# A four-stage hybrid decoder trunk: the first three units of layer 0 on unnormalised halves, setup in another order, and small transfers issued by the weights' queue

## What was changed

It does five things. The norm of layer 0 no longer stands ahead of units 0 to 2: their activations are `x * mix_norm` without the reciprocal root, split into `first_hi` (ScalarE) and `first_lo` (VectorE); the sums of squares and the spread run on TensorE between tiles of units 0 and 1, and the reciprocal root, copied to `rsb`, is multiplied into the results of the three units as VectorE takes them out. The two first weight units are requested ahead of x. The setup of the S5 states on ScalarE and VectorE stands in another order, and the turns stand behind units 2 and 3. GpSimd makes the powers by doubling and requests its parameters earlier. The transfers of `uu` (`states_in`) and of `ys` (`outputs_out`, but the last block's) are issued by SyncE, the weights' queue, whose loop over units is unrolled, in both layers.

```diff
 # SyncE
+            for u in range(2):
+                sp.dma_start(raw[u][:, :], W[u, :, :]).then_inc(raw_landed[u], 16)
             for m in range(DK):
-                sp.dma_start(hs[:, m, :], xT[:, m, :]).then_inc(x_landed, 16)
...
+                sp.dma_start(hs[:, m, :], xT[:, m, :]).then_inc(x_landed[m // 4], 16)
+            sp.dma_start(raw[2][:, :], W[2, :, :]).then_inc(raw_landed[2], 16)
+            def states_in(l):
+                sp.wait_ge(u_out, 64 * (l + 1))
+                for j in range(L):
+                    sp.dma_start(uu[j * GC:(j + 1) * GC, :, :],
+                                 u_d[:, :, j, :].rearrange("g h c -> h g c")).then_inc(u_in, 16)
+            def outputs_out(l, b):
+                sp.wait_ge(ys_ready, l * NB + b + 1)
+                for j in range(L):
+                    sp.dma_start(y_d[b * GB:(b + 1) * GB, :, j, :].rearrange("g h c -> h g c"),
+                                 ys[j * GC:(j + 1) * GC, b % 2, :, :]).then_inc(y_out[b % 2], 16)
+            for u in range(RING, UNITS):
+                for l in range(LAYERS):
+                    k = u - mix_u[l]
+                    if k == MT + 5:
+                        states_in(l)
+                    b, part = divmod(k - 12, 3)
+                    if part == 0 and 0 <= b < NB - 1:
+                        outputs_out(l, b)
                 s, n = use(u)
                 sp.wait_ge(lo_ready[s], n)
 # GpSimd
-            for k in range(2, L + 1):
-                product(apr[:, k, :], api[:, k, :], apr[:, k - 1, :], api[:, k - 1, :], apr[:, 1, :], api[:, 1, :])
+            n = 1
+            while n < L:
+                ar, ai = apr[:, 1:n + 1, :], api[:, 1:n + 1, :]
+                br, bi = (x[:, n, :].unsqueeze(1).to_broadcast([P, n, SP2]) for x in (apr, api))
...
+                n *= 2
 # ScalarE
+                    for m in range(DK):
+                        act.wait_ge(x_landed[m // 4], 64)
+                        a.activation(first_hi[m][:, :], hs[:, m, :], ACT.Copy, scale=col("mix_norm", 0, m))\
+                            .then_inc(first_hi_ready, 1)
+                        if m < 4:
+                            square(0, m)
+                    split_hi(2)
                 act.wait_ge(ss_ready, i + 1)
...
+                if i == 0:
+                    act.wait_ge(spread_ready, 1)
+                    a.activation(halves(rsb[:, :]), spread(0), ACT.Copy).then_inc(rsb_ready, 1)
                 for m in range(DK):
+                    if i == 0 and m == 2:
+                        split_hi(3)
...
-                    if k == 4:
-                        act.wait_ge(u_out, 64 * (l + 1))
-                        for j in range(L):
-                            act.dma_start(uu[j * GC:(j + 1) * GC, :, :],
-                                          u_d[:, :, j, :].rearrange("g h c -> h g c")).then_inc(u_in, 16)
...
-                        act.wait_ge(ys_ready, n + 1)
-                        for j in range(L):
-                            act.dma_start(y_d[b * GB:(b + 1) * GB, :, j, :].rearrange("g h c -> h g c"),
-                                          ys[j * GC:(j + 1) * GC, b % 2, :, :]).then_inc(y_out[b % 2], 16)
 # VectorE
+            def first_halves():
+                def low(m):
+                    dve.wait_ge(first_hi_ready, m + 1)
+                    v.scalar_tensor_tensor(out=first_lo[m][:, :], in0=hs[:, m, :], scalar=col("mix_norm", 0, m),
+                                           in1=first_hi[m][:, :].bitcast(F32), op0=ALU.mult, op1=ALU.subtract)\
+                        .then_inc(first_lo_ready, 1)
+                dve.wait_ge(x_landed[0], 64)
+                for m in range(4):
+                    low(m)
+                    dve.wait_ge(x_landed[1], 64)
+                    tt(hn[:, 4 + m, :], hs[:, 4 + m, :], hs[:, 4 + m, :], ALU.mult).then_inc(sq_ready, 1)
+                for m in range(4, DK):
+                    low(m)
+                split_lo(2)
+            def first_out(k):
+                arrived(k)
+                dve.wait_ge(rsb_ready, 1)
+                sums = side[:, 2:4, 0:TH] if k == 2 else acc[:, k, :, 0:TH]
+                tt(uperm[:, k, :, :].rearrange("p j (b c) -> p b c j", b=2), sums.rearrange("p b (c j) -> p b c j", j=L),
+                   rsb[:, :].rearrange("p (b c j) -> p b c j", b=2, j=L), ALU.mult).then_inc(acc_free[k % 2], 1)
...
+                    if i == 0 and m == 2:
+                        first_out(0)
+                        first_out(1)
+                        split_lo(3)
                 if i < 3:
                     lower(DK - 1)
+                if i == 0:
+                    first_out(2)
...
-            mixer(0, (turns, softplus))
+            mixer(0, {2: turns, 3: more_turns, 4: softplus})
 # TensorE, first_units
+                    if start and k == 4:
+                        for m in range(DK):
+                            add_squares(0, m)
+                    if start and k == 6:
+                        spread_inverse(0)
 # TensorE, mixer
-                first_units(u0, xl_at_norm(2 * l))
-                for k in range(2, U_IN):
+                first_units(u0, xl_at_norm(2 * l), l == 0)
+                if l == 0:
+                    unit(2, [(j, 0, first_hi[j], first_lo[j], j == 0, j == DK - 1) for j in range(DK)],
+                         sums=(side[:, 2:4, :],))
+                for k in range(2 if l else 3, U_IN):
```

More of the change, by code:

```diff
@@ L176, in build @@
         dt1 = place("dt1", [P, GB * P], at=f)
+        f = [start + 4 * 15 * T, start + 4 * 24 * T]
+        first_hi = [place(f"first_hi{m}", [P, T], F32R, at=f) for m in range(DK)]
+        first_lo = [place("first_lo7", [P, T], F32R, at=f)]
         LR = shared(4 * (14 * T + T + 3 + 8))
@@ L199, in build @@
                "rden", "t1", "t2", "t3")}
+        f = [LR()[0] + 4 * 3 * T, LR()[0] + 4 * 8 * T]
+        first_lo = [place(f"first_lo{m}", [P, T], F32R, at=f) for m in range(5)] + first_lo
+        f = [LR()[0] + 4 * 12 * T, LR()[0] + 4 * 14 * T]
+        first_lo[5:5] = [place(f"first_lo{m}", [P, T], F32R, at=f) for m in (5, 6)]
         UU = shared(4 * GROUPS * NC)
@@ L204, in build @@
         yt = place("yt", [P, MT, L, NC], at=UU())
+        ys_at = cursor[0]
         ys = place("ys", [P, 2, GB, NC])
+        rsb = place("rsb", [P, T], at=[ys_at, cursor[0]])
         rs = place("rs", [P, T], at=[LR()[0] + 4 * 8 * T, LR()[1]])
@@ L305, in build @@
         acc_free = [sem(f"acc_free{i}") for i in range(2)]
-        x_landed, small_landed = sem("x_landed"), sem("small_landed")
+        x_landed, small_landed = [sem("x_landed0"), sem("x_landed1")], sem("small_landed")
+        first_hi_ready, first_lo_ready, rsb_ready = sem("first_hi_ready"), sem("first_lo_ready"), sem("rsb_ready")
         const_ready = sem("const_ready")
@@ L333, in build @@
             sem(n) for n in ("lg_done", "ex_ready", "d_ready", "mask_ready", "pos_done", "slot_ready", "table_ready"))
-        zero_set, zeroed, tok_done, hn_tok_ready, hs_tok_ready, scattered, gm_landed = (
-            sem(n) for n in ("zero_set", "zeroed", "tok_done", "hn_tok_ready", "hs_tok_ready", "scattered", "gm_landed"))
+        zeroed, tok_done, hn_tok_ready, hs_tok_ready, scattered = (
+            sem(n) for n in ("zeroed", "tok_done", "hn_tok_ready", "hs_tok_ready", "scattered"))
         unit_landed = [sem(f"unit_landed{i}") for i in range(RAWS)]
@@ L382, in spread @@
             w = 2 * quarter(i)
+            if i == 0:
+                return side[:, 0:2, w // 2:w // 2 + w]
             return acc[:, 0, 1, 0:2 * w].rearrange("p (b c) -> p b c", b=2) if i == 3 else side[:, 2:4, 0:w]
@@ L507, in _ @@
             pool.dma_start(rbs[:, :], rb).then_inc(prep_pool, 16)
-            pool.wait_ge(prep_act, 4)
+            for r in range(2):
+                pool.dma_start(gw[:, r, :, :], wg[0, :, r, :, :]).then_inc(wg_landed, 16)
+            for b in range(2):
+                pool.dma_start(pbuf[:, b, :, :], s5m[0, b, :, :, :]).then_inc(pb_landed[b], 16)
+            pool.wait_ge(prep_act, 5)
             t1, t2 = pp["t1"][:, :], pp["t2"][:, :]
@@ L513, in _ @@
             tt(api[:, 1, :], pp["mag"][:, :], s, ALU.mult)
[L515 to L526, removed]
+            pool.wait_ge(prep_dve, 4)
             link(g.tensor_scalar(pp["num"][:, :], apr[:, 1, :], 1.0, 0.0, ALU.subtract, ALU.add))
@@ L536, in _ @@
             tt(cfi[:, :], t1, pp["rden"][:, :], ALU.mult)
-            for k in range(2, L + 1):
-                product(apr[:, k, :], api[:, k, :], apr[:, k - 1, :], api[:, k - 1, :], apr[:, 1, :], api[:, 1, :])
+            n = 1
+            while n < L:
+                ar, ai = apr[:, 1:n + 1, :], api[:, 1:n + 1, :]
+                br, bi = (x[:, n, :].unsqueeze(1).to_broadcast([P, n, SP2]) for x in (apr, api))
+                z1, z2, z3, z4 = (x[:, o:o + n * SP2].rearrange("p (k e) -> p k e", k=n) for x in (pt1, pt2) for o in (0, 256))
+                g.tensor_tensor(z1, ar, br, ALU.mult)
```

(109 more changed lines are left out.)

13 lines of the change are left out of this document (7 added, 6 removed).

## The program it belongs to

```python
hs = jnp.concatenate([meta, x], axis=1)
for layer in range(DEPTH):
    hn = rmsnorm(hs, mix_norm[layer])     # y * lax.rsqrt(mean(y*y) + EPS) * g
    z = hn @ w_in[layer]
    u_s5 = z[..., :o_x]                   # 512 columns: input of the S5 branch
    x_lru = z[..., o_x:o_g]               # 512: input of the recurrent branch
    g_lru = z[..., o_g:o_m]               # 512
    gates = jax.nn.sigmoid(z[..., o_m:] + merge_bias[layer])
    y_a = s5_branch(u_s5, lam_re, lam_im, log_dt, ...) @ s5_w_proj[layer]
    y_b = rglru_branch(x_lru, g_lru, ...) @ lru_w_proj[layer]
    hs = hs + (gates_0 * y_a + gates_1 * y_b) @ w_out[layer]
    ...                                   # feed-forward stage
```

## The kernel as it stood

| what | before |
|---|---|
| time, median of 3 runs | 1863.75 us (1859.61 to 1864.2) |
| profiled execution: its own time, and its span | 1853.77 us, 1852.3 us |
| busy share of TensorE, VectorE, ScalarE, GpSimd | 93%, 54%, 42%, 26% |
| TensorE busy, 0 to 20, 20 to 40, 40 to 50, 50 to 60, 60 to 80, 80 to 100 us | 4.32, 10.31, 9.49, 6.65, 13.55, 20.00 us |
| granted clock, 40 to 50, 50 to 60, 60 to 80, 80 to 100 us | 1.00, 0.83, 0.81, 0.94 |
| share of the DMA engines, 50 to 60, 60 to 80, 80 to 100 us | 0.42, 1.01, 0.29 |
| layer 0: the eight loads of `uu` | issued by ScalarE's queue in 7.91 us from 67.60 us on; 6.2, 9.1, 9.9 us to landing (least, median, most) |

### Profiler output for the unedited kernel

One profiled execution on the slowest core, in us unless ns is written; L12 is line 12 of the kernel. 1 busy time (PEld: TensorE's weight loads), 2 busy tenths in 40 slices (PEclk: granted clock), 3 DMA queues, 4 the chain that ended last, 5 costly groups with the idle time before them and its releaser, 6 DMA issues.

```text
span 1852.3 us, 28892 instructions
## 1 busy us (share of the span) xinstructions
PE 1721.4 (93%) x11100; PEld 1535.0 (83%) x11100; DVE 1002.7 (54%) x1289; ACT 781.0 (42%) x974; POOL 490.3 (26%) x1201
## 2 busy tenths in 40 slices
PE   4799999998999999998999998997999999999993
PEld 3799898998999999998887886766788877877872
DVE  5647445634333233324455746537854966866885
ACT  4244444223222122223343444325644754755783
POOL 5799892002000000005479990002000000000001
PEclk9898999999999999999898999998999999999996
DMA  3621222347222222333522222408955976976994
GB/s 121 118 76 55 63 76 64 94 136 296 91 91 91 87 86 89 91 92 130 98 58 74 64 84 68 150 0 332 387 191 195 372 268 225 363 270 226 349 369 168
DMA packets 98810, 289.75 MB, mean 156 GB/s; under 512 B 27120, under 2 KB 27248, under 8 KB 98560
## 3 DMA queue, kind: packets, MB, share of 16 engines
q1 hardware_dynamic: 66960, 241.37, 38.0%
q0 software_dynamic: 9120, 32.02, 4.8%
q10 hardware_dynamic: 22608, 14.71, 3.8%
HBM read 259.82 MB, written 28.24 MB: 156 GB/s over the span
## 4 chain that ended last, share of the span: by engine, by line
PE 76%; DVE 6%; POOL 4%; issue 4%; ACT 4%; DMA 3%; ACTq 2%; SPq 0%; POOLq 0%; DVEq 0%
PE acc L1652 40%; PE acc L1911 7%; PE acc L1913 7%; PE acc L1912 7%; PE side L1652 2%; PE acc L1909 2%; DMA mraw<-in_W 2%; PE side L1750 2%; PE acc L1910 2%; PE acc L1696 1%; ACTq L883 1%; ACTq L819 1%; POOL pt L496 1%; PE side L1712 1%; PE side L1957 1%
## 5 line engine op out<-in xcount | busy, mean ns | idle before, releaser
L1652 PE MATMUL acc<-xh,wh 128*128 128x264 f32 (+1 forms) x1600 | 380.3, 308 | 6.3 <-DVE wl L1108 3.3
L1108 DVE TENSOR_TENSOR mwl<-mraw,mwh 128x1024 fp32r<-128x1024 f32 x288 | 337.5, 1219 | 74.1 <-ACT mwh L1003 73.3
L1652 PE MATMUL acc<-xl,wh 128*128 128x264 f32 (+1 forms) x1600 | 374.8, 304 | 0.0
L1652 PE MATMUL acc<-xh,wl 128*128 128x264 f32 (+1 forms) x1600 | 373.2, 303 | 0.0
L1108 DVE TENSOR_TENSOR wl<-raw,wh 128x1024 fp32r<-128x1024 f32 x164 | 203.3, 1241 | 287.9 <-ACT wh L702 287.2
L1003 ACT ACTIVATE mwh<-mraw 128x1024 fp32r<-128x1024 f32 x288 | 288.4, 1053 | 62.4 <-PE acc L1913 32.8
L1652 PEld LDWEIGHTS acc<-xh,wh 128*128 128x128 f32 x1600 | 260.8, 192 | 26.6 <-issue 13.1
L1652 PEld LDWEIGHTS acc<-xh,wl 128*128 128x128 f32 x1600 | 259.8, 192 | 10.2
L1652 PEld LDWEIGHTS acc<-xl,wh 128*128 128x128 f32 x1600 | 260.4, 192 | 9.3
L702 ACT ACTIVATE wh<-raw 128x1024 fp32r<-128x1024 f32 x164 | 172.2, 1052 | 171.0 <-PE acc L1652 142.7
L1911 PE MATMUL acc<-mwh,xth 128*128 128x512 f32 x432 | 171.3, 397 | 7.9 <-ACT ytok L1069 5.4
(11 more groups left out here) (395 smaller groups left out, 2907.2 us busy)
## 6 DMA issues: line engine op xcount, KB each, us to landing
mraw<-in_W SPq DMA_DIRECT2D x288, 512.0 KB, 5.8
raw<-in_W SPq DMA_DIRECT2D x164, 512.0 KB, 3.6
xg_d<-zero POOLq DMA_DIRECT2D x15, 512.0 KB, 9.9
yg_d<-ytok POOLq DMA_DIRECT2D x9, 512.0 KB, 3.7
xt<-xg_d POOLq DMA_DIRECT2D x8, 512.0 KB, 8.1
yg_d<-zero POOLq DMA_DIRECT2D x5, 512.0 KB, 21.4
hs<-in_xT SPq DMA_DIRECT2D x8, 264.0 KB, 4.8
u_d<-uperm ACTq DMA_DIRECT2D x8, 264.0 KB, 2.1
```

Of the source, the lines that this page charges most:

```text
L1108: return v.tensor_tensor(out, a, b, op)
L1652: ins = mm(out, w, x[:, t0:t1], start=first and i == 0, stop=last and i == 2)
```

## A guess before measuring

Through the first mixer's early part TensorE bounds the kernel only once it has work. Gains of 14 to 15 us (units), 3 to 4 (states), perhaps 1 to 2 (output stores) and 2 (second layer) made about 20: 1844 us, range 1833 to 1856.

## Measured

Run time went down by 1.6%.

| | before | after |
|---|---|---|
| time, median of 4 runs | 1861.68 us (1856.47 to 1864.2) | 1831.1 us (1828.9 to 1832.92) |
| ratio, 95% interval | | 0.9842 (0.9815 to 0.9869) |
| profiled execution: its time, its span | 1853.77 us, 1852.3 us | 1832.92 us, 1831.3 us |
| TensorE's last product of unit 3 ends | 62.7 us | 48.3 us |
| start of the last S5 copy of layer 0 (`y1h`) | 306.2 us | 292.9 us |

The change took off 1.6%, about 30 us by the medians. The two traces differ by 21.0 us of span only: before's trace is of an execution quicker than the four timed runs of this table. Of these 21 us, 13.3 are there at the end of layer 0's S5 branch, 12.3 when layer 1's unit 3 is copied out, and 19.9 at the end of layer 1's S5 branch: two steps, one in each mixer.

What follows compares the result with a forecast made beforehand.

Steps and rivals of the forecast that it cites:

- The early units: Layer 0, units 0 to 2 on halves made straight from x: unit 3 ends near 48 us, 14 to 15 us earlier.
- The states in layer 0: First mixer, weights' queue issues the states: 6.4 us taps' wait goes, states land about 3 us late, 3 to 4 us won.
- the output stores: Output stores leave ScalarE: perhaps 1 to 2 us of the other taps' waits won.
- The second layer: Second layer's taps cost 5.8 us; the wait for the states takes back over half, leaving 2 us won.
- The sum: All gains, in both layers, together: about 20 us, giving 1844 us.
- The way to the other side: Both mixers: each block waits 2 us for weights queued behind states and outputs; ends near 1875 us; slower by over 0.3%: 0.05.

## Review

### Why the forecast gain was too small: the price of a pause in the second layer, and a quick base

It forecast 1844 us, 20 us faster, in a range from 1833 to 1856 us. Measured were 1831.1 us against 1861.68, a ratio of 0.9842 (0.9815 to 0.9869): faster as forecast, by half as much again, and 2 us below the range.

**The main cause.** Two things made the kernel faster. The transfers of states and outputs left ScalarE's queue: this alone took it to 1838.69 us (ratio 0.9877). The first three units no longer wait for the norm (together with the new order of the setup, the powers and the earlier requests, which were not tried apart): this alone took it to 1843.03 us (ratio 0.990). In the traces the transfers bring 4 us in layer 0's mixer and 7 in layer 1's (238.2 us from unit 3's copy to the last S5 copy before, 231.2 with the transfers alone, 230.6 with the whole change), and the early units 9 us in layer 0.

**The early units: right in time, too large as a gain.** The prediction set their first product at about 16 us, the copy of the spread at 33 us and the end of unit 3 near 48 us, 14 to 15 us earlier. Measured: 15.62 us, some 32.5 us (the spread starts at 30.85 and VectorE's first use of the copy at 32.6 us), and 48.3 us against 62.7, 14.4 us. What it left out is that part of this is given back: with the units alone early, the rest of layer 0's S5 branch took 247.6 us instead of 243.5, and only 9 us reached its end. Why the rest takes longer was not followed.

**The states in layer 0: right in size, with a longer wait than forecast.** The wait of 6.4 us for the taps (the small tile that ScalarE copies for each S5 block) was to go and a wait of about 3 us for the states to come, a gain of 3 to 4 us, and 1 to 2 us more from the output stores. The taps' wait went; the states were waited for 6.0 us. Of these, 2 to 3 us arose because their loads stood on SyncE behind a weight unit's load, which was issued at 55.89 us, once VectorE had freed its slot. With the taps of the later blocks no longer waited for either, the transfers still brought 4 us there, of 4 to 6 forecast.

**The second layer: the step that failed.** The prediction read the 5.8 us of waits for the taps as the price, took back over half of it for the wait for the states, and came to 2 us. Measured with the transfers alone: 7.0 us in that mixer (238.2 to 231.2). TensorE's waits hardly changed there (11.7 us idle before, 12.2 after); the busy time of the same 1315 instructions fell from 226.5 to 219.0 us, at a mean clock of 0.96 instead of 0.93. At the taps' wait of 4.1 to 4.4 us a stretch at 1.2 GHz began in all three traces in which ScalarE issues the states' loads, and 524 TensorE instructions from unit 3's copy on kept it busy for 83.4 to 83.7 us; in the three in which SyncE issues all transfers and no delay was added, they took 76.4 to 76.7 us at full clock. With a pause of 3.4 us put back into the changed kernel, 6.8 us at half clock came with it, and of the 5.0 us by which these instructions then ended later 2.3 were waiting and 2.7 the slower clock. By the medians that kernel took 6.1 us more (1836.2 against 1830.12 us), which is less sure: two of its runs lie 3 us above and two 9 us. The prediction's own table had granted clocks of 0.81 to 0.94 between 50 and 100 us, but it did not price a pause with what comes with it.

**The sum held in the first pair of traces by luck.** They differ by 21.0 us, about the 20 of the forecast, because two errors cancel: the early units brought 5 us less than their 14 to 15, and the second layer 5 us more than its 2.

**The base: what is left of the miss.** The rows came from an execution of 1853.77 us, and the sum was taken off a median of 1863.75 us. Second traces of both kernels, of executions near their medians, differ by 31.3 us. Lengths of four pieces of the span, in us:

| | before, first trace | before, second | after, first | after, second |
|---|---|---|---|---|
| up to the last S5 copy of layer 0 | 306.2 | 308.9 | 292.9 | 290.9 |
| from there to unit 3's copy in layer 1 | 579.4 | 582.6 | 580.4 | 579.9 |
| from there to the last S5 copy of layer 1 | 238.2 | 242.1 | 230.6 | 228.5 |
| the rest | 728.5 | 726.1 | 727.4 | 729.1 |
| span | 1852.3 | 1859.7 | 1831.3 | 1828.4 |

In the second pair layer 0 gives 18.0 us, which the terms for it had right (18 to 21), and layer 1's mixer 13.6 us, where 2 were forecast: 7.8 us of it are busy time and 5.8 us waits. The timed runs say the same of the clock: its mean was 0.958 to 0.967 in 30 runs of the kernel before (0.962 on average), 0.966 in the execution that the rows are of, and 0.970 to 0.975 in all eight runs of the changed kernel. An estimate from these: 0.004 of clock over 1860 us is some 15 us more at half clock, so up to 7 us. That this is all that made the first execution quick is not shown; from run to run clock and time go together only loosely.

**What stays open.** Against 1861.68 us each part alone took more (18.6 us the units and 23.0 us the transfers) than it adds to the other (7.6 us the units, 1838.69 to 1831.1; 11.9 us the transfers, 1843.03 to 1831.1). Against the 13 runs of the kernel before that were timed beside the two parts (median 1856.51 us) they took 13.5 and 17.8 us, which sum to 31.3, about the whole change. The intervals reach some 7 us to either side, so whether the parts overlap is not shown.

**The way to the other side** (the weights' queue stands behind the states and outputs, and each block waits 2 us for weights) did not come about: no trace with the transfers on SyncE has such waits in every block; only the states' loads themselves stood 2 to 3 us in that queue.

### What to carry to other kernels

Before taking a wait of TensorE as the price of a pause, compare the busy time of the same instructions in stretches with and without it: a stretch at half clock may come with the pause. Here the waiting was half of the cost or less. An engine that computes for the critical path should not issue a row of transfers if another engine can: eight of them held ScalarE for 5.6 to 7.9 us, and issued by the weights' queue they landed after about as long. And when rows come from one execution, hold its time against the median before subtracting anything.

### What the runs showed of the hardware that was not expected

**The clock falls at short pauses too.** In layer 1 of the kernel before, TensorE waited 4.4 us for the taps and then 1.1 us for the next block's taps (start, length, what; in brackets the wait ahead of it):

```profile
897.07 3.68 PE L1750 MATMUL side<-taps,ident 128*128 128x64 f32 x16 [4.38 <-ACT taps L856]
...
927.91 2.67 PE L1750 MATMUL side<-taps,ident 128*128 128x64 f32 x16 [1.12 <-ACT taps L856]
```

At the first the clock fell to 1.2 GHz for 10.2 us, from 894.8 us on, and behind the second for 6.8 us, from 929.0 us on. Not every pause had a fall: in the changed kernel the 2.0 us for the states and the 1.9 us for VectorE, 10 us apart, had none. So the length of a pause alone does not tell whether the clock falls.

```profile
889.84 0.41 PE L1847 MATMUL side<-uu,m 128*128 128x66 f32 x2 [2.02 <-DMA uu<-u_d]
...
899.63 0.44 PE L1855 MATMUL side<-uu,m 128*128 128x66 f32 x2 [1.92 <-DVE sr L1147]
```

**Issuing, not moving.** The slowest of the eight loads of `uu` in layer 0 landed 8.5 to 10.3 us after its issue in the three traces in which ScalarE's queue issues them, and 8.6 to 10.0 us after it in the five in which SyncE's does. The Trainium skill, page DMA: Bandwidth & Descriptors, section Issuing engines are not separate DMA queues, says that the queues share the same engines and that another issuer saves only the time to initiate a transfer, usually small. The first half agrees with these landings. The time to initiate was not small here: 7.9 us in layer 0 of the kernel before, on the engine that held up TensorE.

**VectorE and GpSimd.** A multiply of VectorE that takes 0.43 us took 4.2 us in four of the eight traces, of the kernel before as of the changed one. After, lines of the timeline:

```profile
893.84 0.31 POOL L622 TENSOR_TENSOR pt<-apr,bx 128x64 f32<-128x64 f32 x1
893.98 4.20 DVE L1147 TENSOR_TENSOR cr<-turned,cosT 128x260 f32<-128x260 f32 x1
...
897.61 0.28 POOL L623 TENSOR_TENSOR pt<-api,by 128x64 f32<-128x64 f32 x1
897.97 1.32 POOL L626 TENSOR_TENSOR m1t<-pt,pt 128x512 f32<-128x512 f32 x1
```

It began 0.14 us after the first of sixteen short multiplies of GpSimd, which follow without a gap, and ended 0.29 us behind the last. The Trainium skill, page SBUF — State Buffer, section Who interferes with whom, says that a VectorE instruction with two inputs in the SBUF and a GpSimd instruction that reads it exclude each other, and the second to issue waits. The row agrees; here the multiply got through only behind the last of sixteen short instructions, not between two of them. In the kernel with the pause of 3.4 us put back such a multiply (4.18 us) lies inside a later wait of TensorE of 6.9 us.
